# The compressed branch of a sample's block attention, moved one stage ahead

**Profile.** One profiled execution on the slowest core, in us unless ns is written; L12 is line 12 of the kernel. 1 busy time (PEld: TensorE's weight loads), 2 busy tenths in 40 slices (PEclk: granted clock), 3 DMA queues, 4 the chain that ended last, 5 costly groups with the idle time before them and its releaser, 6 DMA issues. The chain is left out here.

```text
span 2068.5 us, 46493 instructions
## 1 busy us (share of the span) xinstructions
PE 1959.7 (95%) x19082; PEld 1470.9 (71%) x19082; DVE 1050.3 (51%) x2617; ACT 773.6 (37%) x1687; POOL 385.2 (19%) x424
## 2 busy tenths in 40 slices
PE   7999999989998999997997998899999999999998
PEld 7888888856666877875665444777888788788533
DVE  3211131158874444435774243667777877777332
ACT  0000011168774444342776010345445544544300
POOL 5432333336650000003541100000000000000000
PEclk9999999999998999998999998999999999999999
DMA  6334323453149999986663914499998998998730
GB/s 180 103 119 95 78 66 82 71 140 105 50 162 322 399 379 386 387 346 236 226 245 117 294 22 122 146 293 295 319 308 277 310 311 281 305 311 298 236 126 26
DMA packets 221953, 443.39 MB, mean 214 GB/s; under 512 B 60816, under 2 KB 182176, under 8 KB 205104
## 3 DMA queue, kind: packets, MB, share of 16 engines
q1 hardware_dynamic: 214288, 364.57, 55.0%
q0 software_dynamic: 7456, 75.86, 10.0%
HBM read 413.70 MB, written 165.23 MB: 280 GB/s over the span
## 5 line engine op out<-in xcount | busy, mean ns | idle before, releaser
L2264 PE MATMUL three<-x1T,arena 128*128 128x256 f32 x768 | 207.0, 397 | 3.7 <-DVE rec_qq L2655 3.7
L580 POOL TENSOR_TENSOR late<-late 128x512 f32<-128x512 f32 (+2 forms) x76 | 112.2, 1476 | 219.4 <-PE pab_bZ L368 126.4
L2563 POOL TENSOR_TENSOR rec_v_own<-rec_rows,row_own 64x512 f32<-64x512 f32 x16 | 16.6, 1040 | 729.7 <-PE rec_bX L2379 598.1
L2264 PEld LDWEIGHTS three<-x1T,arena 128*128 128x128 f32 x768 | 137.4, 193 | 19.1 <-DVE rec_qq L2655 4.1
L848 ACT ACTIVATE ap_sc<-ap_sc,ap_nmax 128x256 f32<-128x256 f32 (+1 forms) x192 | 106.3, 557 | 5.1 <-DVE ap_nmax L872 5.0
L1456 DVE COPY sa_kT<-sa_bT 128x512 f32<-128x512 f32 x80 | 55.2, 690 | 94.5 <-PE sa_bT L1312 94.4
L872 DVE CUSTOM_DVE_ANT_0 ap_sc<-ap_bS,ap_bias 128x256 f32<-128x256 f32 (+1 forms) x192 | 86.2, 486 | 14.0 <-DMA ap_bias<-in_bias_p 9.6
L907 POOL TENSOR_SCALAR ap_sc<-ap_sc,ap_rden,sgl 128x256 f32<-128x256 f32 (+3 forms) x128 | 76.8, 612 | 40.0 <-DVE ap_rden L880 39.7
L1456 ACT COPY sa_kT<-sa_bT 128x512 f32<-128x512 f32 x80 | 46.9, 586 | 98.8 <-PE sa_bT L1312 98.6
L1475 DVE COPY sa_xT<-sa_bT 128x512 f32<-128x512 f32 x64 | 43.8, 684 | 64.9 <-PE sa_bT L1377 64.5
L2264 PE MATMUL three<-rec_T,arena 128*128 128x256 f32 x256 | 63.8, 392 | 8.8 <-DVE rec_gg L2655 8.3
(11 more groups left out here) (505 smaller groups left out, 4583.4 us busy)
## 6 DMA issues: line engine op xcount, KB each, us to landing
out<-in_cache_a_k SPq DMA_DIRECT2D x8, 8160.0 KB, 30.0
out<-in_cache_a_v SPq DMA_DIRECT2D x8, 8160.0 KB, 29.6
arena<-in_cache_a_k SPq DMA_DIRECT2D x40, 1024.0 KB, 8.5
arena<-in_cache_a_v SPq DMA_DIRECT2D x40, 1024.0 KB, 9.1
arena<-in_w_in_c SPq DMA_DIRECT2D x64, 512.0 KB, 6.7
late<-in_w_in_ab SPq DMA_DIRECT2D x128, 64.0 KB, 2.4
late<-in_w_in_ab SPq DMA_DIRECT2D x8, 1024.0 KB, 5.3
ap_bias<-in_bias_p SPq DMA_DIRECT2D x16, 512.0 KB, 3.9
```

The source lines that it names most:

```text
L580: nc.gpsimd.tensor_tensor(to, a, b, op).then_inc(sums, 1)
L2264: last = nc.tensor.matmul(bank[:, 0:SEQ // 2], left[:, k, :], right[:, k, :], start=(first and k == 0), stop=(k == 3), skip_group_check=True)
L2563: nc.gpsimd.tensor_tensor(v_own[:, :, :], sV[h % 2].unsqueeze(1).broadcast_to([TS, HALF_NB, P]), row_own[:, :].unsqueeze(2).broadcast_to([ ...
```

**Starting point.**

- median of three runs: 2076.14 us (2073.19 to 2078.51)
- profiled execution: its time, its span: 2070.61 us, 2068.5 us
- busy PE, VectorE, ScalarE, GpSimd: 1959.7, 1050.3, 773.6, 385.2 us
- granted TensorE clock, mean: 0.977
- block-sparse stage: first block scores, last block sums: 952.0 us, 1083.7 us

**Computes.**

```python
kc, vc = compress(k...), compress(v...)          # 32 rows -> 1: silu((rows + pe) @ w1) @ w2
s = einsum('btgrd,bngd->bgrtn', q, kc) * SCALE   # 128 compressed blocks a sample
p = softmax(s);  o_cmp = einsum('bgrtn,bngd->btgrd', p, vc)
ps = p.sum(r), then summed over pairs            # 64 scores of selection blocks
idx = top_k(where(forced, FORCE, ps), 16)        # blocks that the selected branch sees
o_slc = attention over the rows of the chosen blocks;  o_win = attention over 512 rows
o_b = g0 * o_cmp + g1 * o_slc + g2 * o_win
```

**Modification.** Scores (M), group sums and transposed weights (G) and output (O) of the compressed branch become three fills a sample in the stage ahead, at the ends of steps 5b+10, 5b+11 and 5b+13 (for the last two samples at the latest step 44 and after). The selection is spread over VectorE's step 5b+12 and leaves `drop` for all samples; `ad` and `ad_x` of sample 0 are made there as well. The compressed output is stored from there. The compression's quarters in the last eight steps go two a step, and `xT` has three buffers where it had four. The block-sparse stage loses its round -1, the bank `bM` and the compressed column of its outputs; it makes `ad` of the next sample from `drop`.

```diff
 def attend_and_compress
+        return min(BEHIND + 3 * (NS - BEHIND) // 2 + 2 * (s + 1 - NS), NQ + 2)   # was (5 * (s + 1 - NS) + 3) // 4
...
+    def blocks_of(s):
+        return next((b for b in range(NB) if s == min(NF * b + 10, STEPS - 4)), None)
...
+        for kind, late_by in (("M", 0), ("G", 1), ("O", 3)):
+            fills += [(kind, blocks_of(s - late_by))] if blocks_of(s - late_by) is not None else []
...
@@ tensor, at the end of step s: blocks(of s), groups(of s-1), weigh_blocks(of s-3)
+                def blocks(b):
+                    pair = pair_of("M", b)
+                    for half in range(2):
+                        nc.tensor.matmul(pair[half][:, 0:P], own_b(b), kc[:, b, :], start=True, stop=True).then_inc(turned[half], 1)
+                def groups(b):
+                    pair = pair_of("G", b)
...
+                    pe.wait_ge(pc_ready, b + 1)
+                    nc.tensor.transpose(pair[0][:, 0:P], pc[:, :], ident[:, :]).then_inc(turned[0], 1)
+                    nc.tensor.matmul(pair[1][:, 0:P], group[:, :], pc[:, :], start=True, stop=True).then_inc(turned[1], 1)
+                def weigh_blocks(b):
+                    pair = pair_of("O", b)
+                    both(pe, copied, number["R", 2 * b + 1] + 1)
+                    for g in range(KVB):
+                        r = slice(HD * g, HD * g + HD)
+                        nc.tensor.matmul(pair[g][r, 0:HD], pT_c[:, r], vc[:, b, r], start=True, stop=True).then_inc(turned[g], 1)
@@ scalar, behind the softmax exponential of the step
+                    if blocks_of(s - 1) is not None:
+                        both(act, copied, number["M", blocks_of(s - 1)] + 1)
+                        nc.scalar.activation(pc[:, :], pc[:, :], ACT.Exp, bias=cmax[:, :], accum_out=cden[:, 0:1]).then_inc(c_exp, 1)
@@ vector, towards the end of step s
+                    if blocks_of(s - 1) is not None:
+                        block_weights(blocks_of(s - 1))
 def attend_sample_b
-                for b in range(-1, NB + 1):
+                for b in range(NB + 1):
...
@@ vector, in place of select(b + 1)
+                def distances_of(b):
+                    dve.wait_ge(bd_ready, TC * b)
+                    line(nc.vector.tensor_tensor(ad..., drop[:, b, :]..., base..., ALU.add))
@@ gpsimd
                 def distances(b):
-                    pool.wait_ge(ad_ready, b + 1)
+                    if b >= 1:
+                        pool.wait_ge(ad_ready, b)
```

More of the change, by code:

```diff
@@ L1133, in attend_and_compress @@
 def attend_and_compress(nc, z, cache_k, cache_v, o, on, ident, consts, arena, late, ring_in, new_in_ring,
-                        pools, idx, weights, pe_bias, w1_first, w1_first_in, x_first, x_first_in, kc, vc, qd, kT_new_b, loads, next_rows, first, first_in, h_stored):
+                        pools, idx, weights, pe_bias, w1_first, w1_first_in, x_first, x_first_in, kc, vc, qd, kT_new_b, loads, loads_in, sb_base, group, drop, ad, ad_x, o_cmp, next_rows, first, first_in, h_stored):
     NP, NF, NK, RING, BEHIND = HA // 2, 5, 10, 6, 8
     KEYS = NK * P + NT
-    QUAD = 4 * NT
+    QUAD, GONE = 4 * NT, -2e4
     NU, QUARTERS, EACH = 2 * NB, 4, CB // 4
@@ L1163, in results @@
     def results(s):
-        return [(q - 7) // QUARTERS for q in quarters(s) if q % QUARTERS == 3 and q >= 7]
+        return [(q - 7) // QUARTERS for q in quarters(s) if q % QUARTERS == 3 and q >= 7] + [NU - 1] * (s == STEPS - 2)
+    def blocks_of(s):
+        return next((b for b in range(NB) if s == min(NF * b + 10, STEPS - 4)), None)
     fills = [("Q",)]
@@ L1199, in attend_and_compress @@
         wide = s_.sb("wide", [P, 4, HD])
-        xT = s_.sb("xT", [P, QUARTERS, EACH, P])
+        xT = s_.sb("xT", [P, 3, EACH, P])
+        pc, pT_c = s_.sb("pc", [P, P]), s_.sb("pT_c", [P, P])
+        oc = [s_.sb(f"oc{u}", [P, HD]) for u in range(2)]
+        score, score2, top, carrier = s_.sb("score", [P, NSEL]), s_.sb("score2", [P, NSEL]), s_.sb("top", [P, 8]), s_.sb("carrier", [1, 4])
+        cmax, cden = s_.sb("cmax", [P, 1]), s_.sb("cden", [P, 2])
         w2 = [s_.sb(f"w2{u}", [CHID, 2, HD]) for u in range(2)]
@@ L1208, in attend_and_compress @@
         turned, copied = ([s_.sem(f"{n}{u}") for u in range(2)] for n in ("turned", "copied"))
-        stored = [s_.pool_dma_sem(f"stored{u}") for u in range(2)]
+        stored, c_stored = ([s_.pool_dma_sem(f"{n}{u}") for u in range(2)] for n in ("stored", "c_stored"))
+        c_exp, pc_ready, line_sem = (s_.sem(n) for n in ("c_exp", "pc_ready", "line"))
         x_in = [x_first_in, s_.pool_dma_sem("x1_in")]
@@ L1270, in _ @@
                         load_new(s // NF - 1)
-                    if s == NF + 4:
-                        for to, what, sem in loads:
-                            sp.dma_start(to, what).then_inc(sem, 16)
+                    if s == NF + 2:
+                        for to, what in loads:
+                            sp.dma_start(to, what).then_inc(loads_in, 16)
+                    if blocks_of(s - 6) is not None:
+                        store_blocks(blocks_of(s - 6))
                     if s % NF == 1 and s // NF >= 3:
@@ L1277, in _ @@
                     store(b)
+                store_blocks(NB - 1)
             @block.gpsimd
@@ L1390, in hidden @@
                             r = slice(HD * g, HD * g + HD)
-                            last = nc.tensor.matmul(bH[g][:, 0:P], w1[i % 2][r, EACH * f + j, :], xT[r, n % QUARTERS, j, :],
+                            last = nc.tensor.matmul(bH[g][:, 0:P], w1[i % 2][r, EACH * f + j, :], xT[r, n % 3, j, :],
                                                     start=(f == 0 and j == 0), stop=(f == QUARTERS - 1 and j == EACH - 1))
@@ L1425, in _ @@
                         keys(s, 0)
-                    if own_quarters[0] >= 2:
+                    if len(own_quarters) and own_quarters[0] >= 2:
                         hidden(own_quarters[0] - 2)
@@ L1429, in _ @@
                         keys(s, 1)
-                    if own_quarters[0] < NQ:
+                    if len(own_quarters) and own_quarters[0] < NQ:
                         turn_blocks(own_quarters[0])
@@ L1447, in _ @@
                         turn_setup()
-                result(NU - 1)
+                    if blocks_of(s) is not None:
+                        blocks(blocks_of(s))
+                    if blocks_of(s - 1) is not None:
+                        groups(blocks_of(s - 1))
+                    if blocks_of(s - 3) is not None:
+                        weigh_blocks(blocks_of(s - 3))
             def copy_key(eng, copy, half, s, i):
@@ L1472, in copy_blocks @@
                 eng.wait_ge(turned[half], m + 1)
-                if n >= QUARTERS:
-                    eng.wait_ge(h_done, n - QUARTERS + 1)
-                copy(xT[:, n % QUARTERS, :, HD * half:HD * half + HD], bT[m % 2][half][:, :].rearrange("p (c n) -> p c n", n=HD)).then_inc(copied[half], 1)
+                if n >= 3:
+                    eng.wait_ge(h_done, n - 2)
+                copy(xT[:, n % 3, :, HD * half:HD * half + HD], bT[m % 2][half][:, :].rearrange("p (c n) -> p c n", n=HD)).then_inc(copied[half], 1)
             def copy_result(eng, copy, half, i):
@@ L1484, in copy_result, with copy_out @@
                     copy(vc[:, b, r], bT[n % 2][half][:, 0:HD]).then_inc(copied[half], 1)
+            def copy_out(eng, copy, half, b):
+                n, r = number["O", b], slice(HD * half, HD * half + HD)
+                eng.wait_ge(turned[half], n + 1)
+                if b >= 2:
+                    eng.wait_ge(c_stored[b % 2], 16 * (b // 2))
+                copy(oc[b % 2][r, :], bT[n % 2][half][r, 0:HD]).then_inc(copied[half], 1)
             @block.scalar
@@ L1535, in _ @@
                         last.then_inc(copied[0], 1)
-                copy_result(act, nc.scalar.copy, 0, NU - 1)
+                    if blocks_of(s) is not None:
+                        n = number["M", blocks_of(s)]
+                        act.wait_ge(turned[0], n + 1)
+                        nc.scalar.copy(pc[:, :], bT[n % 2][0][:, 0:P]).then_inc(copied[0], 1)
+                    if blocks_of(s - 1) is not None:
+                        n = number["G", blocks_of(s - 1)]
+                        act.wait_ge(turned[0], n + 1)
+                        nc.scalar.copy(pT_c[:, :], bT[n % 2][0][:, 0:P]).then_inc(copied[0], 1)
+                    if blocks_of(s - 3) is not None:
+                        copy_out(act, nc.scalar.copy, 0, blocks_of(s - 3))
             @block.vector
@@ L1559, in outputs, with alone, block_weights @@
                     nc.vector.tensor_reduce(on[b % 2][:, :], wide[:, :, :].rearrange("p h d -> p d h"), AX_X, ALU.add).then_inc(on_ready, 1)
+                line = Line(dve, line_sem)
+                def alone(i, step):
+                    nc.vector.memset(carrier[:, i:i + 1], 0.0)
+                    return step()
+                def block_weights(b):
+                    dve.wait_ge(c_exp, b + 1)
```

(100 more changed lines are left out.)

54 lines of the change are left out of this document (15 added, 39 removed).

**Predicted.** TensorE was taken to lead both stages, busy 37.74 and 36.22 of 40 us. Adding 29 us ahead and removing 17 us in the block-sparse stage gave 12 us slower, 2087 us, 8 times in 10 between 2066 and 2102 us.

**After the run.** New time over old: 1.0055, so slower.

The changed kernel takes 2087.63 us (median of 5 runs, 2080.35 to 2090.09) against 2076.14 us. The ratio is 1.0055 with a 95% interval of 1.0039 to 1.0071, about 11.5 us slower. Its profiled execution took 2080.35 us (span 2078.6 us), the fastest of the five, and 10.1 us longer than the profiled one of before.

The account below looks back on a forecast made before the run.

Parts of the forecast that it names:

- 29 us in the stage ahead: Stage ahead: small fills 18 us, waits about 12, last sample's chain 2, less about 3 swallowed; together 29 us added.
- 17 us in the block-sparse stage: Block-sparse stage: about 4 us gained at its start and 13 us over seven samples, together 17 us.
- matmuls only change place and the sum is one of waits: Both stages: the matmuls themselves only move between them, so the effect is a sum of waits.
- The cost of the three small fills a sample: Stage ahead: a small fill takes about 0.97 us, estimated 2.3 us a sample, 18 us in all.
- The wait for the block weights: Stage ahead, group sums: TensorE waits for exponentials, about 3 us in one-quarter steps, below 1 in two-quarter steps; about 12 us.
- 2 us for the last sample: End of the stage ahead: the last sample's chain adds 2 us.
- the waits would swallow 3 us of others: Stage ahead: the new waits absorb about 3 us of other waits, lowering the added cost.
- The start was to gain 4 us: Block-sparse start: second sample's addend made after GpSimd's last distances (966.4 us), not the second selection (971.1 us); about 4 us gained.
- 1.8 us for each of seven samples: Block-sparse stage, later samples: less VectorE, ScalarE and TensorE work and waits saves about 1.8 us each, 13 us.
- The ready weights, the strongest way to the other side: Weights ready when TensorE arrives, block-sparse loop gives over 3 us a sample; near 2062 us. Faster by over 0.3%: chance 0.22.

**Why the prediction was right.**

The change made the kernel 11.5 us slower because it put a chain of dependent work into a stage in which TensorE has a fixed order and no slack. In front of the transposition of the block weights TensorE stood idle for 15.0 us, in eight waits, each until 0.145 us after VectorE had finished the weights. With the group sums moved one step later, and nothing else but the weights and the selection around them, the kernel took 2075.1 us instead of 2087.63 us, and its ratio to before, 0.9984 to 1.0011, leaves no difference to be seen. With the group sums left in place but fed a constant it took 2075.13 us. Two different ways of taking the same wait away gave the same 12.5 us by the medians, and 11.8 and 12.5 us by the ratios to before.

The prediction added 29 us in the stage ahead, took off 17 us in the block-sparse stage, and so came to 12 us slower and 2087 us. The mechanism is the one that was measured. Its terms one by one:

- That matmuls only change place and the sum is one of waits: nearly right. TensorE's busy time over the whole kernel is 1959.7 us before and 1959.5 us after.
- The cost of the three small fills a sample (scores, group sums, output) in the stage ahead was put at 18 us. It is 14.3 us of matmuls and about 1 us of handoff waits. Between the profiles of the kernel with the group sums one step later and of the kernel that leaves the branch out, the stage differs by 13.8 us, once the stalls that no engine released are taken off. The price of 0.97 us for a small fill, taken from one place with a wait of 0.31 us, was too high for all three: the fill for the scores shows 0.6 us of handoff waits in all, the output fill 0.6 us. By the medians, moving the work alone costs about 15 us: 2075.1 us with the group sums one step later, 2059.77 us with the branch left out.
- The wait for the block weights was put at about 3 us in steps with one quarter of the compression, below 1 us in steps with two, 12 us in all, and 2 us for the last sample. It was 2.93, 2.89 and 2.28 us in the three steps with one quarter, 1.63 and three times 1.03 us in those with two, and 2.19 us at the end of the stage: 15.0 us. The steps with two quarters came out above 1 us; the sum was 1 us short.
- A term was missing: the lower clock behind the three longest waits inside the stage. There groups of 32 matmuls took 3.59, 3.02 and 2.91 us in place of 2.00 us, 3.5 us more in these groups alone. The fills, put 3 to 4 us too high, made up for it.
- That the waits would swallow 3 us of others is not shown. The stalls that no engine released fell from 7.2 to 4.5 us, but they differ by 5 us between profiles of kernels without such waits. In all, the stage ahead grew by 26.4 us, where 29 us were forecast.
- The gain in the block-sparse stage was put at 17 us, and the profiles show 10.2 us, in three parts:
  - The start was to gain 4 us, and gained 3.3 us (26.2 us to the second sample's keys before, 23.0 us after). The second sample's addend does wait for GpSimd's last distances of the first, 1.78 us in the trace, as forecast. TensorE's mean granted clock over the start was 0.57 after and 0.73 before.
  - From the second sample's keys to the last sample's the stage took 119.7 us before and 110.4 us after, 1.55 us a round on the average of six, where 1.8 us for each of seven samples were forecast.
  - There is no seventh round with a selection to lose. The kernel before selects a round ahead: the second sample's selection lies in the start, and the last block sums, at 1083.7 us, lie ahead of the last sample's keys at 1097.9 us. Behind these only two groups of 0.34 us for the compressed output fall away. From the last sample's keys to the merge the stage even grew, from 36.3 to 38.6 us. TensorE's granted clock over the outputs of the last sample was 0.81 there, and 1.00 before; four groups of matmuls that took 3.73 us together took 5.91 us.
- The medians give more than the profiles. With the branch left out, where only the block-sparse stage differs from before, apart from edits that cost nothing, the kernel is 0.67% faster than before, 13.9 us (8.7 to 19.1). Of these its own block-sparse stage shows 9.8 us. So 17 us was too high by the profiles and lies within what the medians allow.
- That the total, 2087 us, came within 1 us of 2087.63 us is luck in part. By the profiles the gain was 7 us too large and the added cost some 3 us, which alone would leave 16 us; 6.1 us less lie in code that did not change. Behind the two stages all four profiles of kernels with the changed block-sparse stage are shorter than the one of before (927.9 to 931.8 us against 934.3 us). With one profile of before it stays open whether that is chance or an effect of the change.

The ready weights, the strongest way to the other side, are what two of the experiments made: with them the kernel comes out even with before and not at 2062 us, since the moved work itself costs as much as the block-sparse stage gains.

**What to carry to other kernels.**

Work moved off one stage's path has to find idle time in the next, and where TensorE is busy 94% of that stage it finds none: price it at its full busy time. A dependent chain of several engines (scores, exponential, weights, sums) goes into such a stage only with its links far enough apart that TensorE never arrives early; the distance is read from the engine in between, here ScalarE, with a table load of 1.28 us and two exponentials of 1.37 and 0.38 us. Moving the last link one step later repaid 12.5 us with no work removed. Count behind a long wait also what the clock takes: groups of 32 matmuls took 2.91 to 3.59 us there in place of 2.00 us. And before stages of two profiles are compared, take out the stalls that no engine released, 4.5 to 12.4 us here.

**What the runs showed of the hardware.**

- The table load is a row of 1.28 us, and the exponential starts 1.29 us after it began (697.01 to 698.30 us). The Trainium skill, in "ScalarE: Activation LUTs", section "What ACT_TABLE_LOAD costs", gives about 1283 ns for the load and about 1380 ns more for a drain. The trace agrees with the first figure and shows no gap for the second; here the measured 1.28 us decides.
- In the kernel before, one multiplication of VectorE on a 128x128 tile took 4.15 us:

```profile
962.32 4.15 DVE L2010 TENSOR_SCALAR sb_pc<-sb_pc,sb_cden 128x128 f32<-128x128 f32 x1
```

  Its median is 0.286 us, and it ended at 966.47 us, just behind GpSimd's additions, which ran without a gap up to 966.38 us (the one of 965.35 us, 1.03 us long, was the last). In the changed kernel the same operation takes 0.286 to 0.288 us all eight times, in a stage where GpSimd only issues gathers. The Trainium skill, in "SBUF — State Buffer", section "SBUF: two separate sides", says that VectorE, in some of its modes, and GpSimd share a pair of ports that one of them holds for a whole instruction while the other is blocked; the trace agrees with that, with 4.15 us against 0.286 us, at this one place. VectorE's addition of the distances to the scores, at 961.51 us, ran its usual 0.69 us beside the same additions. TensorE waited 3.50 us for the late weights.
- TensorE's clock in the last round of the block-sparse stage: the same bursts, with the same waits of 1.74 and 1.30 us for ScalarE's copies, ran at the granted clock 1.00 (2.4 GHz) before, and in all four kernels with the changed stage fell for a part of it to the lower level (1.2 GHz), with a mean of 0.64 to 0.90. A weighing of 32 matmuls took 1.15 us at the upper level and 1.98 us at the lower. TensorE's timeline, of before and of the changed kernel:

```profile
1119.39 1.15 PE L1826 MATMUL sb_bO<-arena,sb_pT 128*64 128x64 f32 x32 [1.74 <-ACT sb_pT L1914]
...
1122.49 1.15 PE L1826 MATMUL sb_bO<-arena,sb_pT 128*64 128x64 f32 x32 [1.30 <-ACT sb_pT L1914]
```

```profile
1131.98 1.69 PE L1928 MATMUL sb_bO<-arena,sb_pT 128*64 128x64 f32 x32 [1.74 <-ACT sb_pT L2006]
...
1136.03 1.98 PE L1928 MATMUL sb_bO<-arena,sb_pT 128*64 128x64 f32 x32 [1.30 <-ACT sb_pT L2006]
...
1140.35 1.15 PE L1928 MATMUL sb_bO<-arena,sb_pT 128*64 128x64 f32 x32 [1.30 <-ACT sb_pT L2006]
```

  The windows over the last sample's outputs, the granted clock the third number from the right, of before and of the changed kernel:

```profile
1113.00:1131.30 18.30, 12.26 (x295) 10.51 (x293) 3.96 (x27) 12.16 (x32) 0.00 (x0) 1.00 0.04 9
```

```profile
1128.00:1145.80 17.80, 11.51 (x235) 9.92 (x230) 1.93 (x13) 11.38 (x29) 0.00 (x0) 0.81 0.03 6
```

  One difference stands ahead of these bursts in all four: the 0.34 us of matmuls for the compressed output are gone, and the wait in their place is 1.15 to 1.16 us instead of 0.89 us. With one profile of each kernel it stays open whether this or the shorter rounds bring the fall about, or chance does.
- In the stage ahead TensorE has stalls of 0.2 to 4.1 us that no engine released, most of the long ones near 643 to 656 us; their sum of 4.5 to 12.4 us differs from profile to profile as much as the effects under study. The traces show that TensorE waits there for its program, which a DMA queue of the kind "instruction" reads in. In the kernel that leaves the branch out (packets, MB, share of 16 engines):

```profile
q8 instruction: 152, 2.49, 0.5%
```

  All 39 such stalls of the five profiles ended 1.23 to 1.62 us after one of these packets, of 16384 bytes, had landed, and within each kernel they lie whole multiples of 256 TensorE instructions apart, to within two (matmuls and weight loads counted together). 152 packets of 256 make 38912, and that kernel has 38004 such instructions. In the stall of 3.85 us that ended at 646.08 us, the packet ran from 643.15 to 644.56 us. Some 50 packets fall into the stage, and 4 to 13 of them were late; the DMA engines are busy 0.96 of the time there before and 0.90 after. Why just these were late is not shown.
